# A decoder layer: the samples' key scores with the queries as the loaded side, and two tables loaded earlier

## The diff under test

Scores of the selected keys: the queries of a sample (8 columns) are loaded, and 512 transposed keys move past them, so the scores come out as 8 rows of 512. Four samples' rows stand at partitions 0, 32, 64 and 96. ScalarE copies them from PSUM into five row buffers in SBUF (zeroed once by VectorE), TensorE transposes a buffer in blocks of 128 once for the four samples, and VectorE adds the bias in one instruction for each sample and group of four blocks.

Prompt stage: two tables move from the late load to the load at the program's head, TensorE waits for the late load from the fifth step on and VectorE from the eighth, and GpSimd zeroes only off-diagonal parts, in another order, and fills a query buffer with two instructions for four. Two small tiles of the gate stage get other addresses.

```diff
     c["negtri"] = -1.0 * (a >= b)
+    c["causalneg"] = NEG * (a >= b)
     c["negones"] = -np.ones((128, 128))
     c["causal01"] = 1.0 * (a < b)
-    c["causalneg"] = NEG * (a >= b)
...
-        c_early, c_late = consts_at["negtri"][0], consts_at["onehot8"][0]
+        c_early, c_late = consts_at["negones"][0], consts_at["onehot8"][0]
...
-            for b in QAbd + QBbd:
-                last = G.memset(b[:, :, :, :], 0.0)
-            last.then_inc(S2["bd_zero"], 1)
-            pool.wait_ge(S2["bd_zero"], 1)
+            def off_diagonal(b):
+                G.memset(b[64:128, :, 0, :], 0.0)
+                return G.memset(b[0:64, :, 1, :], 0.0)
+
+            off_diagonal(QAbd[0]).then_inc(S2["bd_zero"], 1)
             for t in range(NT):
...
-                for a in range(2):
-                    for hh in range(2):
-                        r = slice(64 * hh, 64 * hh + 64)
-                        last = G.tensor_scalar(QAbd[t % 2][r, a, hh, :], TT[r, a, cols], 0.125, None, ALU.mult)
+                for hh in range(2):
+                    r = slice(64 * hh, 64 * hh + 64)
+                    last = G.tensor_scalar(QAbd[t % 2][r, :, hh, :], TT[r, 0:2, cols], 0.125, None, ALU.mult)
                 last.then_inc(S2["bdA"], 1)
+                if not t:
+                    for b in (QAbd[1], QBbd[0], QBbd[1]):
+                        last = off_diagonal(b)
+                    last.then_inc(S2["bd_zero"], 1)
...
-            pe.wait_ge(S2["c2_in"], 16)
+            pe.wait_ge(S2["bd_zero"], 1)
             for x in range(len(units) + 3):
                 u = x - 1
+                if x == 4:
+                    pe.wait_ge(S2["c2_in"], 16)
...
-            dve.wait_ge(S2["c2_in"], 16)
             for u in range(len(units) + 2):
+                if u == 7:
+                    dve.wait_ge(S2["c2_in"], 16)
...
+        score_rows = [v[:, :, :].rearrange("p a b -> p (a b)") for v in (VSt, VWt, KWt)] + [tmp(512), tmp(128)]
...
             def score(b, g):
                 i = b * NKT + g
                 pe.wait_ge(S3["kt_evac"], i + 1)
-                if g == 0 and b >= 2:
-                    pe.wait_ge(S3["sel_used"], b - 1)
+                if i >= 2:
+                    pe.wait_ge(S3["row_evac"], i - 1)
+                to = bank(7 * (i % 2))[32 * (b % 4):32 * (b % 4) + 8, :]
                 if g < NKT - 1:
-                    for n in range(4):
-                        c = 8 * (4 * g + n)
-                        MM(bank(7 * (b % 2))[:, c:c + 8], KT[i % 4][:, n * 128:n * 128 + 128], qpair[:, b, :, :].rearrange("p a b -> p (a b)"),
-                                  start=True, stop=True)
+                    last = MM(to, qpair[:, b, :, :].rearrange("p a b -> p (a b)"), KT[i % 4][:, :], start=True, stop=True)
                 else:
-                    MM(bank(7 * (b % 2))[:, 128:132], KT[i % 4][0:64, 0:128], qpair[0:64, b, 0, :], start=True, stop=True)\
-                        .then_inc(S3["sel_scored"], 1)
+                    last = MM(to[0:4, 0:128], qpair[0:64, b, 0, :], KT[i % 4][0:64, 0:128], start=True, stop=True)
+                last.then_inc(S3["row_scored"], 1)
+
+            def columns(b, g):
+                at = NKT * (b // 4) + g
+                pe.wait_ge(S3["row_evac"], b * NKT + g + 1)
+                if at >= 2:
+                    pe.wait_ge(S3["sel_used"], at - 1)
+                for n in range(4 if g < NKT - 1 else 1):
+                    last = TR(bank(5 + at % 2)[:, 128 * n:128 * n + 128], score_rows[g][:, 128 * n:128 * n + 128], ident)
+                last.then_inc(S3["row_tp"], 1)
 
             def sample(b):
                 for g in range(NKT):
                     turn(b, g)
                     if g:
                         score(b, g - 1)
+                    if g >= 2 and b % 4 == 3:
+                        columns(b, g - 2)
                 score(b, NKT - 1)
+                if b % 4 == 3:
+                    for g in (NKT - 2, NKT - 1):
+                        columns(b, g)
...
                     A(dst, src, ACT.Copy).then_inc(S3["kt_evac"], 1)
-
+                    if g:
+                        rows(b, g - 1)
+                rows(b, NKT - 1)
+
+            def rows(b, g):
+                i = b * NKT + g
+                act.wait_ge(S3["row_scored"], i + 1)
+                if b >= 4:
+                    act.wait_ge(S3["row_tp"], g + 1)
+                r, w = (slice(32 * (b % 4), 32 * (b % 4) + 8), 512) if g < NKT - 1 else (slice(32 * (b % 4), 32 * (b % 4) + 4), 128)
+                A(score_rows[g][r, :], bank(7 * (i % 2))[r, 0:w], ACT.Copy).then_inc(S3["row_evac"], 1)
...
-            def sel_keys(b):
-                dve.wait_ge(S3["sel_scored"], b + 1)
-                V.tensor_tensor(SC4[:, b, :, 0:NSEL], bank(7 * (b % 2))[:, 0:4 * NSEL].rearrange("p (r h) -> p h r", h=4),
-                                bsel.rearrange("p r h -> p h r"), ALU.add).then_inc(S3["sel_used"], 1)
+            def sel_keys(quad):
+                for g in range(NKT):
+                    at = NKT * quad + g
+                    dve.wait_ge(S3["row_tp"], at + 1)
+                    for j in range(4):
+                        b, ps = 4 * quad + j, bank(5 + at % 2)
+                        if g < NKT - 1:
+                            last = V.tensor_tensor(SC4[:, b, :, 8 * g:8 * g + 8].rearrange("p h (n x) -> p h n x", n=4),
+                                                   ps.rearrange("p (n c) -> p n c", n=4)[:, :, 32 * j:32 * j + 8].rearrange("p n (x h) -> p h n x", x=2),
+                                                   bsel[:, 8 * g:8 * g + 8, :].rearrange("p (n x) h -> p h n x", n=4), ALU.add)
+                        else:
+                            last = V.tensor_tensor(SC4[:, b, :, NR:NSEL], ps[:, 32 * j:32 * j + 4][:, :, None],
+                                                   bsel[:, NR:NSEL, :].rearrange("p r h -> p h r"), ALU.add)
+                    last.then_inc(S3["sel_used"], 1)
```

More of the change, by code:

```diff
@@ L1482, in build @@
         assert cursor[0] <= SMALL - 1024, cursor[0]
+        score_rows = [v[:, :, :].rearrange("p a b -> p (a b)") for v in (VSt, VWt, KWt)] + [tmp(512), tmp(128)]
+        assert cursor[0] <= SMALL - 1024, cursor[0]
         KT = [VA[:, 2 * n:2 * n + 2, :].rearrange("p a b -> p (a b)") for n in range(4)]
         by_blk = lambda v: v.rearrange("p (b k) -> p b k", b=NB)
-        names = ("zeroS", "q8_in", "gall_in", "qT_tp", "qT_ready", "g_exp", "g_ready", "kt_tp", "tail_zero", "kt_evac", "sel_scored",
+        names = ("zeroS", "q8_in", "gall_in", "qT_tp", "qT_ready", "g_exp", "g_ready", "kt_tp", "tail_zero", "kt_evac", "rows_zero", "row_scored", "row_evac", "row_tp",
                  "sel_used", "mm_used", "km_doneS", "km_readyS", "kcS_done", "kcS_sq", "kcS_ss", "kcS_r", "kcS_ready",
@@ L1701, in turned @@
                     A(dst, src, ACT.Copy).then_inc(S3["kt_evac"], 1)
+                    if g:
[8 more added lines that the diff above has]
+                A(score_rows[g][r, :], bank(7 * (i % 2))[r, 0:w], ACT.Copy).then_inc(S3["row_evac"], 1)
+            act.wait_ge(S3["rows_zero"], 1)
             act.wait_ge(S3["gall_in"], 16)
@@ L1755, in near_keys @@
                 dve.sem_inc(S3["mm_used"], 1)
-            def sel_keys(b):
-                dve.wait_ge(S3["sel_scored"], b + 1)
-                V.tensor_tensor(SC4[:, b, :, 0:NSEL], bank(7 * (b % 2))[:, 0:4 * NSEL].rearrange("p (r h) -> p h r", h=4),
-                                bsel.rearrange("p r h -> p h r"), ALU.add).then_inc(S3["sel_used"], 1)
+            def sel_keys(quad):
[12 more added lines that the diff above has]
+                    last.then_inc(S3["sel_used"], 1)
+            for v in score_rows:
+                last = V.memset(v, 0.0)
+            last.then_inc(S3["rows_zero"], 1)
             dve.wait_ge(S3["km_doneS"], 1)
@@ L1772, in _ @@
             V.tensor_reduce(kq8, by_blk(sqS), AX.X, ALU.add).then_inc(S3["kcS_ss"], 1)
-            sel_keys(0)
             near_keys(1)
@@ L1778, in _ @@
             V.tensor_tensor(by_blk(kcn), by_blk(kcn), kn_cmp[0:64, None, :].broadcast_to([64, NB, 64]), ALU.mult).then_inc(S3["kcS_ready"], 1)
-            sel_keys(1)
             near_keys(2)
@@ L1782, in _ @@
             V.tensor_copy(kcTs, bank(3)[0:64, :]).then_inc(S3["kcT_ready"], 1)
-            sel_keys(2)
             near_keys(3)
@@ L1788, in _ @@
             V.tensor_tensor(by_blk(lcs), by_blk(lcs), nml8[:, :, None].broadcast_to([4, NB, 64]), ALU.subtract).then_inc(S3["lcS_ready"], 1)
-            sel_keys(3)
+            sel_keys(0)
             near_keys(4)
@@ L1795, in _ @@
             V.tensor_tensor(by_blk(lcs), by_blk(lcs), lcl8[:, :, None].broadcast_to([4, NB, 64]), ALU.mult).then_inc(S3["pcS_ready"], 1)
-            sel_keys(4)
             near_keys(5)
@@ L1812, in _ @@
             V.tensor_scalar(rk1, rk1, -1.0, 1e30, ALU.add, ALU.mult).then_inc(S3["rank_ready"], 1)
-            sel_keys(5)
             near_keys(6)
-            sel_keys(6)
```

(7 more changed lines are left out.)

## What the kernel has to compute

```python
def layer_sample(x, ..., page_table, lp, rel_bias):
    b, l, _ = x.shape
    gather = lambda c: c[page_table].reshape((b, past) + c.shape[2:])
    bi = branch_inputs(x, lp)
    ...
    ks_blk = to_blocks(jnp.concatenate([gather(c_sk), bi['ks']], axis=1), SEL_BLOCK)
    vs_blk = to_blocks(jnp.concatenate([gather(c_sv), bi['vs']], axis=1), SEL_BLOCK)
    ...
    o_b = nsa_attend(bi['qB'], bi['gB'], q_pos, kcmp, vcmp, ks_blk, vs_blk, kw_all, vw_all, kw_pos, rel_bias)
```

## The kernel as it stood

| what | value |
|---|---|
| time, median of 3 | 2251.76 us |
| the profiled execution's own time | 2251.66 us |
| its span | 2249.7 us |
| mean granted TensorE clock | 0.91 of 2.4 GHz |
| TensorE matmul busy | 1993.6 us (89%) |
| TensorE weight load busy | 1407.1 us (63%) |
| VectorE busy | 844.7 us (38%) |
| ScalarE busy | 530.3 us (24%) |
| GpSimd busy | 446.1 us (20%) |
| mean DMA rate | 134 GB/s |

### One profiled run, no edit

One profiled execution on the slowest core, in us unless ns is written; L12 is line 12 of the kernel. 1 busy time (PEld: TensorE's weight loads), 2 busy tenths in 40 slices (PEclk: granted clock), 3 DMA queues, 4 the chain that ended last, 5 costly groups with the idle time before them and its releaser, 6 DMA issues. The chain is left out here.

```text
span 2249.7 us, 26042 instructions
## 1 busy us (share of the span) xinstructions
PE 1993.6 (89%) x9948; PEld 1407.1 (63%) x9948; DVE 844.7 (38%) x1414; ACT 530.3 (24%) x1132; POOL 446.1 (20%) x548
## 2 busy tenths in 40 slices
PE   5899999977998997986999999999999669999991
PEld 2245555544645786975987787878644257777770
DVE  1233334332255764554666565622111321111114
ACT  1112322323465554212121212121000001111110
POOL 0000000002166520101123232311000043333313
PEclk9999999987898999558999999999999879999996
DMA  8010001002022211735455665534311069998116
GB/s 307 11 50 26 26 26 39 28 12 60 23 90 75 76 39 53 275 123 166 140 185 181 198 202 168 197 112 144 111 57 56 11 277 413 364 364 337 47 47 244
DMA packets 140981, 301.34 MB, mean 134 GB/s; under 512 B 28431, under 2 KB 92600, under 8 KB 127257
## 3 DMA queue, kind: packets, MB, share of 16 engines
q0 software_dynamic: 43840, 197.23, 23.7%
q1 hardware_dynamic: 97050, 102.85, 14.3%
HBM read 294.88 MB, written 36.59 MB: 147 GB/s over the span
## 5 line engine op out<-in xcount | busy, mean ns | idle before, releaser
L819 PE MATMUL PS<-arena,OT 128*128 128x492 f32 (+1 forms) x720 | 318.7, 593 | 7.5 <-ACT small L502 7.5
L2033 PE MATMUL PS<-rows_high,gate_high 128*128 128x344 f32 x768 | 263.4, 343 | 15.7 <-DVE rows_low L2155 15.7
L2034 PE MATMUL PS<-rows_low,gate_high 128*128 128x344 f32 x768 | 249.8, 325 | 0.0
L2035 PE MATMUL PS<-rows_high,gate_low 128*128 128x344 f32 x768 | 249.7, 325 | 0.0
L819 PEld LDWEIGHTS PS<-arena,OT 128*128 128x128 f32 (+1 forms) x720 | 127.5, 183 | 163.5 <-issue 150.9
L2033 PEld LDWEIGHTS PS<-rows_high,gate_high 128*128 128x128 f32 x768 | 148.7, 194 | 45.5 <-issue 38.7
L2034 PEld LDWEIGHTS PS<-rows_low,gate_high 128*128 128x128 f32 x768 | 148.4, 193 | 2.0
L2035 PEld LDWEIGHTS PS<-rows_high,gate_low 128*128 128x128 f32 x768 | 148.3, 193 | 0.0
L2289 PE MATMUL PS<-TT,small 128*128 128x512 f32 (+1 forms) x288 | 136.4, 635 | 1.5 <-PEq L193 1.5
L1974 POOL DMA_INDIRECT TT<-in_cache_sb_k,page_rows x64 | 61.4, 960 | 329.0 <-DVE TT L2126 283.7
L2039 PE MATMUL PS<-OT,small 128*128 128x344 f32 x384 | 126.5, 452 | 0.0
(11 more groups left out here) (500 smaller groups left out, 3210.4 us busy)
## 6 DMA issues: line engine op xcount, KB each, us to landing
gate<-in_w_in SPq DMA_DIRECT2D x32, 512.0 KB, 5.9
slot_rows<-small SPq DMA_DIRECT2D x32, 512.0 KB, 3.2
arena<-in_w_in SPq DMA_DIRECT2D x5, 1968.0 KB, 19.1
OT<-in_x_prompt SPq DMA_DIRECT2D x8, 512.0 KB, 4.7
hT_scratch<-OT SPq DMA_DIRECT2D x8, 512.0 KB, 3.8
small<-in_w_branch SPq DMA_DIRECT2D x32, 128.0 KB, 7.5
arena_last<-in_x_prompt SPq DMA_DIRECT2D x8, 512.0 KB
normed_rows<-arena_last SPq DMA_DIRECT2D x8, 512.0 KB, 2.6
```

The costliest lines, as they stand in the source:

```text
L819: last = MM(bank(PBANK[c])[0:R, 0:CH], hTs[:, j, 0:R], W1[:, j, c * CH:(c + 1) * CH], start=(j == 0), stop=(j == KD - 1))
L2033: MM(G, H[:, k, :], hTh[:, k, cols], start=(k == 0), stop=False)
L2034: MM(G, H[:, k, :], hTl[:, k, cols], start=False, stop=False)
L2035: MM(G, L[:, k, :], hTh[:, k, cols], start=False, stop=(k == KD - 1))
```

## A guess before measuring

TensorE at 1.2 GHz was taken to bound the samples' stage; at 2.4 GHz VectorE would end the 97 us stretch at some 72 us. Saving 25 us less 3 us gave 22 us, so 2231 us, between 2220 and 2246.

## Measured

Change in run time: -1.2%.

The changed kernel took 2217.82 us (median of three runs, 2210.06 to 2228.64) against 2251.76 us. The ratio is 0.9875, 95% interval 0.9834 to 0.9916, so 28 us were won, give or take 9.

A forecast was written before the change was run, and what follows sets the result against it.

The forecast's parts named there:

- the new form by itself: Samples' stage: two 512-column score records cost about 1.8 us at 1.2 GHz, eight old ones 1.75 us; nothing won.
- streaming scores lift the clock: Samples' stage: scores streaming many columns behind a small load raise TensorE from 1.2 to 2.4 GHz.
- The stretch from the first turn to the last score: Samples' stage: 97 us fall to some 72 us, TensorE needing 53 us and VectorE setting the end; 25 us saved.
- 8 us of smaller additions: Samples' stage: VectorE's smaller bias additions add 8 us to its about 55 us of work.
- The 3 us that were forecast behind the last score: End of the samples' scores: last rows' copy, transposes and eight additions cost 3 us of the 25 us saved.
- the head of the prompt stage: Prompt stage's start: wins nothing, as VectorE waits for the page table until 536.20 us and TensorE waits for VectorE.
- a clock that stays at 1.2 GHz for want of work between samples: Samples' stage: TensorE waits for gathers, transposes and tail cost 10 us, giving 2262 us; slower had chance 0.10.

## Review

### Why the prediction was right about the clock and short in its sum

The forecast was 2231 us, in a range of 2220 to 2246. The first median, 2217.82 us, lies 2.2 us below that range; a second set of runs of the same kernel had its median at 2225.77 us, inside it.

**The main cause: TensorE's clock in the samples' stage.** The forecast was that scores which stream many columns behind a small load would lift it from 1.2 to 2.4 GHz. Before, the clock granted there was 0.50, that is 1.2 GHz, for 97 us on end, although TensorE was recorded as busy for 95.64 of them. After, it was 0.93 on average from the first turn to the last score. The stage fell from 143.6 to 121.1 us, and with that part of the change alone the kernel took 2225.85 us against 2248.72 us. The test of the cause is the kernel before with 128 columns (the sample's 8 query columns sixteen times over) moving behind each load of keys where 8 moved, and nothing else changed. Its clock over that stretch was 0.88. It took 2219.91 us against 2247.49 us, ratio 0.9875, the same ratio as the whole change, and its samples' stage took 113.5 us. A sentence of the Trainium skill bears on this (TensorE: Matmul & The Clock Gate, section "What's actually happening"): the default state is throttled, and activity releases the throttle. The traces agree that what the engine does releases it, but records that covered 95.64 of 97 us did not release it here.

**That the new form by itself (8 query columns loaded, 512 key columns moving, scores coming out as rows) wins nothing: right.** For a group, which is four blocks of 128 keys, at 1.2 GHz the forecast had a pair of new score records at about 1.8 us against 1.75 us for the eight old ones. With the new scores alone in the kernel before, the first pair took 1.80 us at a clock of 0.50, and 34 transposes come on top. At the full clock the row form is the dearer one: 1.54 us for a group where the old records with 128 moving columns take 1.33 us, and 7.6 us more for the stage (121.1 against 113.5 us). Of these, 5.1 us lie before the last score, where TensorE's records cover 66.2 us, 5.0 us of them transposes of the rows, against 61.6.

**That streaming scores lift the clock: right for this change, too wide as a reason.** Adding a 376-column matmul to each group beside the eight old records left the clock at 0.50 and cost 47 us (2295.58 us). It did not do to add streaming; the records with 8 columns behind a full load had to go, or be filled. What exactly the clock follows is not settled by this.

**The stretch from the first turn to the last score, forecast at 72 us with VectorE as the limit: the number came, the limit was another.** It took 71.5 us (897.93 to 969.42 us) for 96.5 us. The forecast had TensorE at 53 us, half its old time plus 4 us of transposes, and VectorE at 55 us plus 8 us of smaller additions plus waits. TensorE's records cover 66.2 us, and its waits, 4.0 us for VectorE and 1.2 us for ScalarE, fill the stretch. It was not halved: a group took 1.54 us where half of 2.45 us is 1.23 us, which is 10 us over 32 groups, and the clock was 0.93 on average and not 1.00. VectorE was busy for 55.0 us, for 53.5 us before; its forty additions took 5.1 us and replaced eight of 3.1 us in all, so they added 2 us and not 8. And VectorE did not set the end: with 128 columns moving behind the old loads, the same stretch took 66.4 us with 53.2 us of VectorE's work in it. So TensorE was forecast 13 us too short and VectorE's additions 6 us too long, and it is luck that 72 us came out.

The 3 us that were forecast behind the last score, for the last rows' copy, transposes and additions, were 1.0 us: from the last score to the turning of the maxima it took 4.05 us, for 3.02 us before. The stage gave up 2.5 us there, but the other 1.4 us are in the product with the values, which took 22.2 us for 20.8, in gaps in which TensorE waited for nothing that the profile shows; in a second execution of the same kernel that product took 20.9 us. So the 22.5 us that the stage won, where 22 us were forecast, are in part luck as well.

**That the head of the prompt stage, and with it the whole prompt part, wins nothing: the step that failed.** The prompt part alone (two tables loaded at the head, less zeroing on GpSimd, later waits, two small tiles moved) took 2238.75 us against 2248.72 us (ratio 0.9969, 0.9943 to 0.9994) and, in more rounds, 2238.83 us against 2247.49 us (0.9956, 0.9933 to 0.998): 7 to 10 us that the sum did not have. The reason given for zero, that VectorE waits for the page table anyway, did hold at its own place: that wait was 15.4 us before and after, and VectorE's first unit came within 0.3 us of where it had stood, counted from the stage's start. TensorE started 2.8 us earlier and then waited 5.3 us for VectorE. What failed was to stop at that place. The four traces with this part have a prompt's stage of 362.9 us and a gate stage of 571.7 us on average, the four without it of 365.3 and 574.8 us, so the part has 2.4 and 3.1 us less on average; but single executions of one kernel differ by 9 us in the prompt's stage, so neither stage is shown to hold the gain, and which instruction of the part makes it stays open. Candidates that no run separated are GpSimd's shorter work, the matmuls' earlier start with other dips of the clock behind it, and the other addresses of two tiles in the gate stage.

**The rival, a clock that stays at 1.2 GHz for want of work between samples: did not come.** The clock did fall between samples: it was 0.50 from 919.0 to 920.9 us, after TensorE had waited 3.1 us for VectorE, and from 945.7 to 947.6 us, after a wait of 0.93 us and ten records of 4 rows. Both times it was back at full within the first groups of that sample.

The two traces of before and after alone would have misled: they show 7.3 us less in the gate stage, but that trace of before has the longest gate stage of all eight (577.9 us); its fellows without the prompt part took 571.5, 573.7 and 576.0 us.

### What to carry to other kernels

Where the granted clock stands at half while TensorE is recorded as busy throughout, look at what moves behind each load before anything is restructured: here the same four matmuls of a group (eight records), widened from 8 to 128 moving columns into space that is overwritten or never read, won as much (27.6 us) as the whole change. Price a new form at both clocks, since at an equal clock this one won nothing, and do not halve the old time for the full clock: a group went to 1.54 us and not to 1.23. When a forecast sum comes out, check its terms too: here two of them were wrong in opposite directions. And a wait that hides a gain at one place is no ground to book zero for a change that touches two engines over a whole stage: a run of that part alone would have told.

### What the runs showed of the hardware that was not expected

A matmul of 376 streaming columns for every eight short records did not raise TensorE's clock from 0.50 between 897 and 1050 us, with stretches of 20 us that were busy for 20.00. And widening the moving side from 8 to 128 columns costs little even at the half clock. The first group of sample 0 with 128 columns moving, at a clock of 0.50:

```profile
907.82 2.07 PE L1605 MATMUL PS<-small,VA 128*128 128x128 f32 x8
909.69 1.06 PE L1592 MATMUL PS<-cst,arena 128*128 128x128 f32 x4
```

From its eight records' start to the next transposes are 1.87 us; with 8 columns moving the same first group takes 1.72 us in the kernel before (902.10 to 903.82 us), so sixteen times the columns cost 0.15 us.
